# Routing and experts in one phase: token lists found on the chip, rows gathered in quarters and turned by VectorE

### Which function is being tuned?

```python
DEPTH, SEQ, D_MODEL, N_EXPERTS, TOP_K, EXPERT_FF = 2, 512, 1024, 64, 8, 256

def _moe(x2d, router_w, router_bias, w_gate, w_up, w_down, sh_gate, sh_up, sh_down):
    scores = jax.nn.sigmoid(x2d @ router_w)
    _, top_idx = lax.top_k(scores + router_bias, TOP_K)
    top_s = jnp.take_along_axis(scores, top_idx, axis=-1)
    top_w = top_s / top_s.sum(-1, keepdims=True) * ROUTED_SCALE
    # each expert e: (silu(xs @ w_gate[e]) * (xs @ w_up[e])) @ w_down[e], times the token's weight
    routed = _routed_experts(x2d, top_idx, top_w, w_gate, w_up, w_down)
    shared = (jax.nn.silu(x2d @ sh_gate) * (x2d @ sh_up)) @ sh_down
    return routed + shared

# in each layer
x = _layer_norm(DN_ALPHA * x + mix, ln1_g[i], ln1_b[i])
ffn = _moe(x, router_w[i], router_bias[i], ...)
ple = jax.nn.sigmoid(x @ ple_gate_w[i]) * (p[i] @ ple_w[i])
x = _layer_norm(DN_ALPHA * x + ffn + ple, ln2_g[i], ln2_b[i])
```

### What was edited?

Routing and experts become one phase, in which the passes follow the routing steps on every engine; the branch for further rounds stands behind the experts. The token lists are no longer scattered to DRAM and read back (the scatter is kept only inside the branch). The selection matrix is transposed on TensorE to 64 partitions (one for each expert) by 512 tokens (`lt`), multiplied by a rank that falls with the token number, and VectorE takes 96 tokens in 12 steps of MAX8 and MATCH_REPLACE8 (`pk`); three matmuls spread the lists over the 128 partitions (`lo`). Each row is fetched in four quarters of 256 floats: 4 indirect DMAs for a pass, with quarter q of 32 rows landing on partitions 32q to 32q + 31. VectorE then turns them with 4 transposes in blocks of 32x32, straight to `xgT`; TensorE's transposes of x and their two copies are gone. Two of the three steps that find each token's weights move into the first two passes. The further rounds store to an array of their own.

```diff
+PICKS = SLOTS // 8
...
+        "quarter_base": (2048 + p[:, None] // 32).astype(f),
+        "token_rank": np.broadcast_to((seq - tok).astype(f), (n_exp, seq)),
...
+    pk = [("pk", r) for r in range(PICKS)]
+    steps += [("sg", 0), ("lt",)] + pk[0:3] + [("sh", 0)] + pk[3:5] + [("sg", 1)] + pk[5:6] + [("sd", 0, 0), ("sd", 0, 1), ("sh", 1)]
+    steps += pk[6:8] + [("cnt", 0), ("sg", 2)] + pk[8:9] + [("sd", 1, 0), ("sd", 1, 1), ("sh", 2)] + pk[9:12]
+    steps += [("sg", 3), ("lo",), ("cnt", 1), ("cnt", 2), ("sd", 2, 0), ("sd", 2, 1), ("cnt", 3), ("tot",), ("sh", 3), ("sd", 3, 0)]
+    return steps + [("first_x",), ("sd", 3, 1), ("places",)]
...
+def build_token_table(nc, ctx, T, keep, sem):
...
+                eng.indirect_dma_start(T["token_table"], bass.IndirectOffsetOnAxis(keep["slot_id"][:, i, k:k + 1], 0),
...
+        phase(nc, build_token_table, T, keep)
...
+    xg = sb("xg", [P, 2, 4, QUARTER])
+    shared = [sb("rows_out", [P, 2048]), sb("rows_T", [P, 2048]), sb("hidden", [P, 1280])]
+    y = shared[0][:, :].rearrange("p (a n) -> p a n", a=2)
+    xgT = shared[1][:, :].rearrange("p (a k n) -> p a k n", a=2, k=8)
+    hid = Region(shared[2], 1280)
...
+    spare = [ctx.enter_context(nc.psum_tensor(f"route_bank{n}", [P, 512], F32)) for n in range(3)]
+    A, V = Ring([spare[0], spare[1], by[0], bh], keys_act), Ring([spare[2], bg[0], bg[1], by[1]], keys_dve)
...
-        table = T["token_table"].rearrange("(r s e) o -> r s (e o)", s=SLOTS, e=n_exp)[0]
-        for first, parts in enumerate((((0, 96, 0), (96, 32, 0)), ((0, 64, 32), (64, 64, 0)), ((0, 32, 64), (32, 96, 0)))):
-            for row, n, slot in parts:
-                sp.dma_start(lists[row:row + n, first, :], table[slot:slot + n]).then_inc(lists_in, 16)
...
+        for e in range(R - 1):
+            load_gu(e)
+            load_dn(e)
+        sp.wait_ge(dve_bank_full, V.nth(("sg", 3)))
+        load_gu(R - 1)
...
-        def gather(p):
+        pool.memset(xg[:, 0, :, :], 0.0).then_inc(xg_cleared, 1)
+        pool.wait_ge(xg_cleared, 1)
+        pool.memset(xg[n_exp:P, 1, :, :], 0.0).then_inc(xg_cleared, 1)
+        pool.wait_ge(xg_cleared, 2)
+        pool.wait_ge(x1_stored, 16)
+        pool.wait_ge(dve_bank_copied, V.nth(("lo",)))
+        quarters = T["x1_dram"].rearrange("t (q n) -> (t q) n", q=4)
+        for p in range(PASSES):
             if p >= 2:
-                pool.wait_ge(x_full[1], p - 1)
-            pool.indirect_dma_start(xg[:, p % 2, :], None, T["x1_dram"],
-                                    bass.IndirectOffsetOnAxis(token_col[:, p:p + 1], 0), bounds_check=511, oob_is_err=False).then_inc(x_in[p % 2], 16)
-
+                pool.wait_ge(x_turned, p - 1)
+            for b in range(4):
+                pool.indirect_dma_start(xg[:, p % 2, b, :], None, quarters, bass.IndirectOffsetOnAxis(piece[:, 4 * p + b:4 * p + b + 1], 0),
+                                        bounds_check=2047, oob_is_err=False).then_inc(x_in[p % 2], 16)
+
...
+        def turn_x(p):
+
+            eng.wait_ge(x_in[p % 2], 64 * (p // 2 + 1))
+            if p >= 2:
+                eng.wait_ge(gu_full, p - 1)
+            for b in range(4):
+                ins = eng.transpose(xgT[:, p % 2, :, 32 * b:32 * b + 32], xg[:, p % 2, b, :].rearrange("p (m k) -> p k m", k=8))
+            ins.then_inc(x_turned, 1)
...
+            elif kind == "lt":
+                eng.wait_ge(rank_in, 32)
+                eng.wait_ge(dve_bank_full, V.nth(step))
+                b = V.bank(step)
+                dve(tt(vals[0], b[0:n_exp, :], token_rank, ALU.mult).then_inc(dve_bank_copied, 1), dve_bank_copied)
+            elif kind == "pk":
+                r = a[0]
+                best = lists[:, 8 * r:8 * r + 8]
+                dve(eng.max(best, vals[r % 2]).then_inc(listed, 1), listed)
+                if r + 1 < PICKS:
+                    eng.wait_ge(*dve.latest)
+                    dve(eng.match_replace(vals[(r + 1) % 2], best, vals[r % 2], 0.0).then_inc(dve_done, 1), dve_done)
+                else:
+                    eng.wait_ge(*dve.latest)
+                    dve(eng.tensor_copy(spread.rearrange("p (g q s) -> p g q s", g=3, q=4),
+                                        lists[:, :].rearrange("p (g s) -> p g s", g=3).unsqueeze(2).to_broadcast((n_exp, 3, 4, 32))).then_inc(spread_ready, 1), spread_ready)
+            elif kind == "lo":
+                eng.wait_ge(dve_bank_full, V.nth(step))
+                b = V.bank(step)
+                dve(stt(piece[:, :].rearrange("p (e g) -> p g e", g=3), b[:, 0:4 * PASSES].rearrange("p (g e) -> p g e", g=3), -4.0,
+                        col(base[:, :], P, 3, n_exp), ALU.mult, ALU.add).then_inc(dve_bank_copied, 1), dve_bank_copied)
...
+            elif kind == "first_x":
+                turn_x(0)
+        hidden(0)
+        turn_x(1)
+        for p in range(PASSES):
+            if p + 1 < PASSES:
+                hidden(p + 1)
+            if p + 2 < PASSES:
+                turn_x(p + 2)
+            if p < 2:
+                pick_weights(2 * p)
+                pick_weights(2 * p + 1)
...
-        def flip_x(p):
-
-            b = p % 2
-            pe.wait_ge(x_in[b], 16 * (p // 2 + 1))
-            for n in range(2):
-                if p:
-                    pe.wait_ge(x_copied[n], p)
-                for k in range(4):
-                    src = xg[:, b, :].rearrange("p (m k) -> p k m", k=8)[:, 4 * n + k, :]
-                    ins = pe.transpose(bx[n][:, k * P:(k + 1) * P], src, ident[:, :])
-                ins.then_inc(x_full[n], 1)
...
+            elif kind == "lt":
+                pe.wait_ge(chosen, 4)
+                for i in range(4):
+                    ins = flip(V.bank(step)[0:n_exp, toks(i)], sel[:, i, :])
+                ins.then_inc(dve_bank_full, 1)
+            elif kind == "lo":
+                pe.wait_ge(spread_ready, 1)
+                for g in range(3):
+                    ins = mm(V.bank(step)[:, g * n_exp:(g + 1) * n_exp], spread[:, toks(g)], ident[0:n_exp, 0:n_exp], start=True, stop=True)
+                ins.then_inc(dve_bank_full, 1)
...
-        def take_x(p):
-            act.wait_ge(x_full[0], p + 1)
-            act.copy(xgT[:, p % 2, 0:4, :].rearrange("p a b -> p (a b)"), bx[0][:, :]).then_inc(x_copied[0], 1)
...
-        dve.memset(xg[:, :, :], 0.0).then_inc(cols_ready, 1)
-        dve.wait_ge(lists_in, 16 * 6)
-        for first, parts in enumerate((((0, 96, 0), (96, 128, 1)), ((0, 64, 1), (64, 128, 2)), ((0, 32, 2), (32, 64, 3), (64, 128, 3)))):
-            for lo, hi, e in parts:
-                dve.tensor_copy(token_col[lo:hi, first::3], lists[lo:hi, first, e::4]).then_inc(cols_ready, 1)
...
-                phase(nc, build_routing, T, layer, W, keep)
+                phase(nc, build_experts, T, layer, W, keep)
                 build_more_rounds(nc, T, layer, W, keep)
-                phase(nc, build_experts, T, layer, W, keep)
```

More of the change, by code:

```diff
@@ L1521, in routing_plan @@
     steps = [("xt", k) for k in range(8)] + [("rt", i) for i in range(4)] + [("scale",)]
[L1522 to L1568, removed]
-    block = ctx.enter_context(nc.Block())
[L1572 to L1591, removed]
@@ L1603, in _ @@
                                        token_id[:, i:i + 1], None).then_inc(listed, 16)
         eng.wait_ge(listed, 16 * 4 * TOP_K)
[L1606 to L1634, removed]
@@ L2059, in build_experts @@
 def build_experts(nc, ctx, T, layer, W, keep, sem):
+    alpha, x, ident, ones = T["alpha"], keep["x"], keep["ident"], keep["ones"]
+    x1T, w_gu, w_dn = keep["x1T"], keep["w_gu"], keep["w_dn"]
     n_exp = W["exp_w_gate"].shape[1]
     R, D = EXPERT_RING, DOWN_RING
-    ident = keep["ident"]
+    plan = routing_plan()
+    keys_act = [s for s in plan if s[0] in ("rt", "sh") or (s[0] == "xt" and s[1] % 2)]
+    keys_dve = [s for s in plan if s[0] in ("cnt", "tot", "sg", "sd", "lt", "lo") or (s[0] == "xt" and not s[1] % 2)]
@@ L2068, in sb @@
     def sb(name, shape, dt=F32):
         return ctx.enter_context(nc.sbuf_tensor("expert_" + name, shape, dt))
-    w_gu, w_dn = keep["w_gu"], keep["w_dn"]
-    lists, token_col = sb("lists", [P, 3, n_exp], I32), sb("token_col", [P, PASSES], I32)
-    xg, xgT = sb("xg", [P, 2, 1024]), sb("xgT", [P, 2, 8, P])
-    silu, h, hT = sb("silu", [P, 2, 256]), sb("h", [P, 2, 256]), sb("hT", [P, 2, P])
-    y = sb("y", [P, 2, 1024])
-    bx = [ctx.enter_context(nc.psum_tensor(f"expert_x_bank{n}", [P, 512], F32)) for n in range(2)]
+    xg = sb("xg", [P, 2, 4, QUARTER])
@@ new lines, in build_experts @@
+    early = Region(shared[1], 2048)
+    w_router, sh_silu, sh_h, sh_hT = early.take(8, 64), early.take(2, 256), early.take(2, 256), early.take(2, 2, P)
+    early = Region(shared[2], 1280)
+    biased, left, sel, score = early.take(4, 64), early.take(4, 64), early.take(4, 64), early.take(4, 64)
+    before, expert_code, bias = early.take(P), early.take(64), early.take(64)
+    listing = xg[0:n_exp, 1].rearrange("p a n -> p (a n)")
```

(140 more changed lines are left out.)

371 lines of the change are left out of this document (147 added, 224 removed).

### What does the profiler show before the change?

One profiled execution on the slowest core, in us unless ns is written; L12 is line 12 of the kernel. 1 busy time (PEld: TensorE's weight loads), 2 busy tenths in 40 slices (PEclk: granted clock), 3 DMA queues, 4 the chain that ended last, 5 costly groups with the idle time before them and its releaser, 6 DMA issues. The chain is left out here.

```text
span 3128.1 us, 38247 instructions
## 1 busy us (share of the span) xinstructions
PE 2945.3 (94%) x15208; PEld 1356.7 (43%) x15208; DVE 863.0 (28%) x1558; ACT 569.1 (18%) x1200; POOL 474.7 (15%) x634
## 2 busy tenths in 40 slices
PE   8999999999779999999889999998987899999998
PEld 3546544447423333333345465454464333333333
DVE  1112375213411111111721123761134111111117
ACT  2131232101111111111121312421011111111111
POOL 1000066000410000001210000660004100000022
PEclk9999999999889999999999999999998899999999
DMA  7121142230869999997561212424208799999974
GB/s 155 54 67 54 62 83 61 62 113 14 276 244 418 420 418 416 420 420 298 192 124 54 67 54 71 74 61 81 94 14 277 266 420 414 419 417 421 419 300 174
DMA packets 228551, 662.43 MB, mean 212 GB/s; under 512 B 49729, under 2 KB 130273, under 8 KB 178913
## 3 DMA queue, kind: packets, MB, share of 16 engines
q1 hardware_dynamic: 200192, 583.78, 50.4%
q0 software_dynamic: 28160, 75.96, 7.6%
HBM read 614.61 MB, written 62.13 MB: 216 GB/s over the span
## 5 line engine op out<-in xcount | busy, mean ns | idle before, releaser
L1137 PE MATMUL act_bank<-xT,wring 128*128 128x512 f32 (+1 forms) x1728 | 767.8, 598 | 4.4 <-DMA wring<-in_w_in_dram 2.9
L2163 PE MATMUL expert_gu_bank<-expert_w_gu,expert_xgT 128*32 128x512 f32 (+1 forms) x5120 | 682.1, 596 | 0.0
L1137 PEld LDWEIGHTS act_bank<-xT,wring 128*128 128x128 f32 (+1 forms) x1728 | 321.3, 189 | 410.2 <-issue 407.2
L2163 PEld LDWEIGHTS expert_gu_bank<-expert_w_gu,expert_xgT 128*32 128x32 f32 (+1 forms) x5120 | 197.5, 115 | 410.4 <-issue 398.3
L2189 PE MATMUL expert_y_bank<-expert_w_dn,expert_hT 128*32 128x512 f32 (+1 forms) x2560 | 349.9, 596 | 0.9 <-ACT expert_hT L2213 0.9
L2130 POOL DMA_INDIRECT expert_xg<-x_scratch,expert_token_col x96 | 95.8, 998 | 1045.5 <-PE expert_x_bank L2149 977.2
L2231 DVE TENSOR_TENSOR expert_h<-expert_silu,expert_gu_bank 128x256 f32<-128x256 f32 x96 | 40.4, 421 | 689.7 <-ACT expert_silu L2206 689.7
L2189 PEld LDWEIGHTS expert_y_bank<-expert_w_dn,expert_hT 128*32 128x32 f32 (+1 forms) x2560 | 93.9, 115 | 183.8 <-issue 171.4
L2149 PE MATMUL expert_x_bank<-ident,expert_xg 128*128 128x128 f32 x768 | 113.1, 291 | 52.4 <-DMA expert_xg<-x_scratch,expert_token_col 52.4
L2206 ACT ACTIVATE expert_silu<-expert_gu_bank 128x256 f32<-128x256 f32 x96 | 36.9, 384 | 643.2 <-PE expert_gu_bank L2163 643.2
L980 DVE SCALAR_TENSOR_TENSOR thm<-thm,dve_bank 128x512 f32<-128x512 f32 x64 | 44.0, 687 | 396.0 <-PE dve_bank L1137 394.6
(11 more groups left out here) (338 smaller groups left out, 2840.7 us busy)
## 6 DMA issues: line engine op xcount, KB each, us to landing
expert_w_gu<-in_exp_w_gate_dram SPq DMA_DIRECT2D x128, 1024.0 KB, 14.8
expert_w_gu<-in_exp_w_up_dram SPq DMA_DIRECT2D x128, 1024.0 KB, 19.0
expert_w_dn<-in_exp_w_down_dram SPq DMA_DIRECT2D x128, 1024.0 KB, 13.5
wring<-in_w_in_dram SPq DMA_DIRECT2D x50, 1024.0 KB, 5.6
y_scratch<-expert_y SPq DMA_DIRECT2D x96, 512.0 KB, 14.0
wring<-in_w_branch_dram SPq DMA_DIRECT2D x12, 1024.0 KB, 5.2
wring<-in_w_out_dram SPq DMA_DIRECT2D x8, 1024.0 KB, 5.1
expert_w_gu<-in_ple_gate_w_dram SPq DMA_DIRECT2D x4, 2048.0 KB, 20.5
```

Source lines behind the costliest of these rows:

```text
L1137: ins = mm(out, lhs, rhs, start=n == 0, stop=n == len(pairs) - 1)
L2163: ins = pe.matmul(bg[b][c:c + n, :].rearrange("p (a n) -> p a n", a=2), xgT[:, b, k, c:c + n], w_gu[:, e % R, :, k, :], start=k == 0, stop ...
```

### How long did it take before?

| | |
|---|---|
| median of 3 runs | 3129.95 us (3129.61 to 3140.35) |
| the profiled execution's own time | 3129.99 us, its span 3128.1 us |
| mean granted clock of TensorE | 0.974 |
| PE / DVE / ACT / POOL busy | 94% / 28% / 18% / 15% of the span |
| bytes moved by DMA | 662.43 MB, mean 212 GB/s |
| queues' share of 16 engines' span | q1 50.4%, q0 (GpSimd's) 7.6% |

### What was expected?

Transfers at 419 GB/s were taken to bound the expert passes, with TensorE almost equally full. A layer gains 22 + 22 - 12 - 6 = 26 us, twice 52 us, so 3078 us, range 3030 to 3120.

### Did it help?

Run time went down by 0.74%.

The changed kernel takes 3109.93 us, the median of 5 runs (3104.17 to 3115.62), against 3130.75 us (5 runs) for the kernel before: a ratio of 0.9926, 95% interval 0.9904 to 0.9948, 20.8 us less. The prediction was 3078 us with a range of 3030 to 3120. So the direction holds and the time lies in the range, but the gain is 0.4 of the 52 us forecast.

A forecast was written before the change was run, and what follows sets the result against it.

The forecast's parts named there:

- the seam: Between routing and experts, TensorE waits 52.4 us for the first gathers; about 22 us a layer should go.
- two limits: Steady expert passes: TensorE busy 100 of 100 us, DMA engines' share 1.02 at 419 GB/s, taken as the transfers' ceiling.
- The sign to read: Expert passes: store landing time grows from 13.0 to 17.2 us in 300 us, read as a creeping backlog.
- the reserve of the weight rings: Expert passes: loads landing in 19.0 us, asked some five 9 us experts ahead, let TensorE gain 22 us a layer once.
- the quarters: Expert-pass gathers: 1 KB packets add about 0.5 us a pass, 24 us a layer in full; half, 12 us, counted.
- The two rates of the sum: Quarters' cost: mixers at 247 GB/s when full against experts at 411, for some 0.36 MB gathered a pass.
- The price taken from the mixers: Rate for 1 KB rows: mixers move 106 GB/s at a share of 0.43, or 247 GB/s when full.
- the moved branch: The branch for further rounds, now before the finish, costs about 6 us there.

### Why was the prediction half right?

The main cause of the outcome: in the expert passes the DMA engines were already full, at 419 GB/s. Taking 113 us of transposes off TensorE shortened them by 1.3 us in layer one. The 21 us gained come from the seam between routing and experts, which shrank by 23 us a layer; about half of that was lost again to gathering in quarters (8.4 us) and to the branch that now stands before the finish (4.6 us).

| the 48 passes | layer one, us | layer two, us | rate in us 1000 to 1100, GB/s |
|---|---|---|---|
| kernel before | 582.0 | 582.0 | 419 |
| changed kernel | 587.8 | 589.5 | 412 |
| changed, stores from ScalarE's queue | 586.9 | 586.5 | 414 |
| changed, whole rows gathered | 579.4 | not comparable | 419 |
| changed, whole rows gathered and turned by TensorE | 580.7 | 580.7 | 418 |
| the same, with stores from ScalarE's queue | 581.4 | 581.4 | 418 |
| changed, up weights of only six experts loaded | 530.2 | 530.2 | 334 |

- That two limits lie almost on each other, and that 419 GB/s is the ceiling: right. With some 61 MB a layer less to load the passes fell to 530.2 us and the kernel to 2990.9 us, with TensorE full. With all bytes kept, neither the engine that turns the rows nor the queue that stores them moved the passes of layer one by more than 2 us. The sign to read was the store's landing time, which crept from 13.0 to 17.2 us in 300 us before the change. The Trainium skill, DMA: Bandwidth & Descriptors, Specifications, puts the ceiling of the fabric at 435 GB/s and a core's share of the memory at about 358 GB/s. The trace agrees with the first, and goes beyond the second, with 419 GB/s held for 400 us.
- That a faster TensorE uses up the reserve of the weight rings once, 22 us a layer, and then waits for weights: the wait came, the 22 us did not, and this is the step that failed. Where only the turning moved from TensorE to VectorE, with whole rows in both, the passes shortened by 1.3 us. The changed kernel's TensorE waited 32.5 us for gate and up weights in layer one, and 11.3 us behind the copies of the results. With the stores in another queue, where they landed in 9.0 instead of 26.2 us, the second wait was gone, the weights landed later, the last pass waited 3.29 us for its down weights, and the passes took 586.9 us instead of 587.8. I had counted the reserve as time, from the median landing time of 19.0 us. But the stage ends with its last bytes, and these came no sooner. The last down weights of layer one landed 571.3 us after the first gate and up matmuls in the kernel before, 572.3 us with whole rows turned by TensorE, and 571.1 us with whole rows turned by VectorE. And little of the reserve was left by then in the kernel before: these weights were issued at 1434.48, behind 4 MB for the finish, landed in 16.9 us, and were needed at 1458.45. That leaves 7.1 us, an estimate from one trace of what a faster TensorE could win at most while the bytes come no sooner.
- That the quarters make packets of 1 KB and cost 24 us a layer in full, of which I count 12: a cost was there, somewhat smaller, but not by such packets. With whole rows and the same turning the passes are 8.4 us shorter, and 419 GB/s flow instead of 412. (The two rates of the sum give 0.58 us a pass and 28 us a layer, which I had rounded to 0.5 and 24.) The changed kernel's queues show 48 packets between 512 B and 2 KB in 400 us, and 1412 more under 512 B, with 130 gathers instead of 33. Whether the smaller pieces or the more numerous gathers cost the rate isn't shown. The price taken from the mixers, 247 GB/s, also averaged over unlike moments: where the DMA engines were over 90% busy in that window, they moved from 184 to 373 GB/s.
- That the seam gives 22 us: right, 23.0 and 23.1 us in the two layers. The twelve list steps on VectorE, each one MAX8 and, but for the last, one MATCH_REPLACE8, of about 0.68 us each, fit beside the shared expert's matmuls.
- That the moved branch costs 6 us: right in kind, 4.6 us in layer one and 5.3 us in layer two.

Summed with what was measured in layer one: 23.0 of the seam, less 4.6 for the branch, less 8.4 for the quarters, plus 1.3 for TensorE's relief is 11.3 us; the trace has 12.6. The remaining 1.3 us are in the first pass: its first 64 gate and up matmuls took 8.39 us before, after a wait of 25 us and at a granted clock of 0.65 from 880 to 884 us (a mean between its two levels, 1.2 and 2.4 GHz), and 7.07 us in the changed kernel. The merged kernel that gathers and turns its rows as before has the same 1.3 us (580.7 against 582.0). Two layers make 23 us, against 20.8 us by the medians. With the 22 us of the reserve left out and nothing else altered, the forecast would have been 8 us, with the quarters at their measured price 15 us.

What stays open: VectorE's turning with whole rows and stores out of SyncE's queue wasn't tried, nor was the finish's 4 MB moved behind the last down weights. So how much of the 7 us at the end could be won when both are mended isn't known.

### What carries over to other kernels?

In this stage TensorE and the DMA engines were both full, and a landing time that grew through it was the sign that the DMA queues were the ones behind. Work taken off the compute engine came back as a wait; what moved the time were the bytes, the way they were gathered, and the gap in which little was requested. A prefetch ring isn't time that can be won at will. Measure how long before their use the last weights of the stage land (here 7.1 us), and what stands in the queue ahead of them, such as loads for the next stage. And when a wait carries no name in the profile, find it from the code: here such a wait was 32.1 of TensorE's 38.9 us of waiting in 400 us. A change that merges stages and also reshapes the work should be split: here the merge with the old form of the work is at least as fast (3098 us) as the whole change (3110 us).

### What did the runs show of the hardware?

- The queue from which a DMA is issued decides who waits, not how much flows. From ScalarE's queue the 512 KB store landed in 9.0 us, from SyncE's, behind the weights, in 26.2 us, at 413 and 412 GB/s. The Trainium skill, DMA: Bandwidth & Descriptors, Queues, rings and completion order, says that each DMA engine takes turns between the queues that have work for it; the trace agrees.
- An issue can block its engine when the queues are full: SyncE's two issues of 2 MB took 21.26 us with the DMA engines at a share of 0.98, where an issue otherwise takes down to 0.33 us.
- A block transpose of 128x256 float32 on VectorE, from a source with a stride of 8 elements, took 610 ns in the median, four of them 2.2 us a pass; before the change TensorE's eight transposes took 1.16 us, apart from the two copies.
- Gathers in pieces of 1 KB, four a pass and 11.47 of 164.83 MB in 400 us, lowered the whole rate only from 419 to 412 GB/s. Their packets weren't of 1 KB: 48 lay between 512 B and 2 KB, and 6210 packets carried the 11.47 MB.
- A short wait can cost clock as well. After one of 2.29 us (at 1369.53 with the stores on ScalarE's queue) TensorE's granted clock was 0.57 over the next 4 us, nearly the lower of its two levels (1.2 and 2.4 GHz), and 64 gate and up matmuls took 8.77 instead of 7.07 us; after one of 2.32 us in the changed kernel they took 7.07 us as usual.
